# Memory keys and values computed ahead of the first gate product instead of in the front stage

## The edit

The four products of the memory tokens leave `front`. Tokens and weights are loaded in the load stage, in the hardware queue, into parts of `uh` and `ul` that only the second group of `ffn1` uses; the tokens are turned beside the last four blocks; the products stand in one piece before the first gate product, and their results are stored both as the output and in a scratch tensor `mem_kv`, from which `front` loads them. The tokens are no longer normalised before they are turned: the factor of a row is applied when the product is taken from PSUM. The subtraction that GpSimd did for `Rights` (operand 7) goes to VectorE, in all uses of `Rights`.

```diff
 load_tokens, sync:
             for b in range(TB):
                 sp.dma_start(tok[:, b, :], xp[:, b, :]).then_inc(tok_in[b], 16)
+            early.sync_tokens(sp)
...
             sp.dma_start(m.stream.raw[:, :, :], first).then_inc(m.raw_in, 16)
+            early.sync_weights(sp)
             sp.wait_ge(bias_taken, 1)
 load_tokens, tensor:
                 if half == 1:
                     spread_rstd(b)
+                    early.tensor_turn(pe, b)
+            early.tensor_turned(pe)
 load_tokens, scalar:
             for b in range(TB):
                 square(b + 1)
                 root(b)
+                early.scalar_gain(act, b)
             root(TB)
+            for t in range(2):
+                act.wait_ge(squared, TB + t)
+                early.scalar_square(act, t, junk[:, (TB + 1 + t) % 2, :])
+            early.scalar_root(act)
 load_tokens, vector, at its end:
+            early.vector_shift(dve)
+            early.vector_invert(dve)
 Rights.vector_steps:
         self.difference(dve, 6, 3, 5, j, self.combined)
+        self.difference(dve, 7, 3, 7, j, self.combined_gp)
...
-    def gpsimd(self, gp, j):
-        gp.wait_ge(self.combined, 3 * j + 1)
-        gp.wait_ge(self.gained_act, 2 * K2 * (j + 1))
-        self.difference(gp, 7, 3, 7, j, self.combined_gp)
 Rights.scalar_steps and vector_steps of the second group:
+        if early:
+            early.products_over(act, 3)
...
+        if early:
+            early.products_over(dve, 3)
...
+        if early:
+            early.products_over(dve, 4)
 ffn, tensor:
+            if early:
+                for n in range(len(early.PLACES)):
+                    early.tensor(pe, n)
             for q in range(SIDES):
                 for j in range(2):
+                    if early and group(q, j) == 1:
+                        pe.wait_ge(early.taken, 4)
 ffn, scalar, beside the seven steps of the first group:
+                if early and n == 3:
+                    early.scalar_take(act, 0)
+                if early and n >= 4:
+                    early.scalar_take(act, n - 3)
 ffn, gpsimd:
             lefts.gpsimd(gp, 0)
-            if not entry:
-                rights.gpsimd(gp, 0)
-            rights.gpsimd(gp, 1)
+            if early:
+                for t in range(2):
+                    early.gpsimd_store(gp, t)
 new class EarlyKeys:
+    PLACES = ((0, 0), (1, 0), (0, 1), (1, 1))
+    FIRST_BLOCK = TB - KD // 2
...
+    def sync_weights(self, sp):
+        for half in range(2):
+            for k in range(KD):
+                src = self.w_v[:, k, half * MEM_W:(half + 1) * MEM_W].rearrange("p (a c) -> p a c", c=MEM)
+                sp.dma_start(self.weights(half, k), src).then_inc(self.w_in[half], 16)
...
+    def tensor_turn(self, pe, b):
+        i = b - self.FIRST_BLOCK
+        if i < 0:
+            return
...
+        if i:
+            pe.wait_ge(self.gained, 2 * i)
+        for k in range(2):
+            for t in range(self.MT):
+                last = pe.transpose(self.m.ps[:, 7, k * MEM + t * P:k * MEM + (t + 1) * P],
+                                    self.tok[t][:, i, k * P:(k + 1) * P], self.m.ident[:, :])
+        last.then_inc(self.turned, 1)
...
+    def scalar_gain(self, act, b):
+        i = b - self.FIRST_BLOCK
+        if i < 0:
+            return
+        act.wait_ge(self.turned, i + 1)
+        for k in range(2 * i, 2 * i + 2):
+            act.activation(self.turned_m[k // K2][:, k % K2, :], self.m.ps[:, 7, k % 2 * MEM:(k % 2 + 1) * MEM], ACT.Copy,
+                           scale=self.m.gain[:, G_MEM * KD + k:G_MEM * KD + k + 1]).then_inc(self.gained, 1)
...
+    def tensor(self, pe, n):
+        half, t = self.PLACES[n]
+        pe.wait_ge(self.w_in[half], 16 * KD)
+        for k in range(KD):
+            last = pe.matmul(self.m.ps[:, self.FIRST_BANK + n, :], self.turned_m[k // K2][:, k % K2, t * P:(t + 1) * P],
+                             self.weights(half, k), start=k == 0, stop=k == KD - 1)
+        last.then_inc(self.done, 1)
...
+    def gpsimd_store(self, gp, t):
+        gp.wait_ge(self.taken, 2 * (t + 1))
+        for out in (self.out, self.m.mem_kv):
+            gp.dma_start(out[:, t, :].rearrange("p (a c) -> p a c", c=MEM), self.kv[t]).then_inc(self.stored[t], 16)
 MemoryKeys in front:
     def gpsimd(self, gp):
         gp.wait_ge(self.m.bias_stored, 16)
-        gp.dma_start(self.tok[:, :, :], self.mem_prompt.rearrange("a (t p) d -> p (a t) d", p=P)).then_inc(self.tok_in, 16)
-        gp.dma_start(self.w[:, :, :], self.w_v[:, :, 0:D // 2]).then_inc(self.w_arrived, 16)
...
+        gp.dma_start(self.k[:, :, :], self.m.mem_kv[:, :, 0:MEM_W]).then_inc(self.k_in, 16)
+        gp.dma_start(self.v, self.m.mem_kv[:, :, MEM_W:]).then_inc(self.v_in, 16)
...
     def tensor(self, pe, u):
-        if u == self.U_TURN:
-            pe.wait_ge(self.normed, self.MT)
-            for k in range(KD):
...
-        if u in self.PRODUCTS:
...
         if u == self.U_KT:
-            pe.wait_ge(self.taken, self.MT)
+            pe.wait_ge(self.k_in, 16)
```

More of the change, by code:

```diff
@@ L146, in vector_low, with load_tokens @@
                                  self.m.uh[:, k, chunk(c)].bitcast(F32), ALU.mult, ALU.subtract).then_inc(self.low, 1)
-def load_tokens(nc, m, i, gains, first):
+def load_tokens(nc, m, i, gains, first, early):
     with Stage(nc, "load") as st:
@@ L530, in difference, with scalar_steps @@
         engine.tensor_tensor(self.full(p, j), self.full(a, j), self.full(b, j), ALU.subtract).then_inc(done, 1)
-    def scalar_steps(self, act, j):
+    def scalar_steps(self, act, j, early=None):
+        if early:
+            early.all_stored(act, 0)
         self.scalar_gained(act, 4, 1, 0, j)
@@ L559, in scalar_steps, with vector_steps @@
         yield True
-    def vector_steps(self, dve, j):
+    def vector_steps(self, dve, j, early=None):
         self.vector_gained(dve, 5, 0, 0, j)
@@ L1340, in vector_all, with ffn @@
             self.scale(dve, b)
-def ffn(nc, m, name, which, w_gate, w_up, w_down, rest, next_norm, then, outputs=None, entry=None, block=None):
+def ffn(nc, m, name, which, w_gate, w_up, w_down, rest, next_norm, then, outputs=None, entry=None, block=None, early=None):
     with Stage(nc, name) as st:
@@ L1363, in ffn @@
         hid = st.sbuf("hid", [P, 2, 4, QW])
+        if early:
+            early.keep_rows(hid)
         rights = entry.rights if entry else Rights(st, m, which)
@@ L1515, in _ @@
                 for j in range(2):
-                    prepare = rights.scalar_steps(act, 1) if q == 0 and j == 0 else None
+                    prepare = rights.scalar_steps(act, 1, early) if q == 0 and j == 0 else None
                     for n in range(ALL):
@@ L1566, in take @@
                     add(0, 2, 1)
+                if n == 3 and early and group(q, j) == 1:
+                    early.all_stored(dve, 1)
                 if n == 3 and i and not up:
@@ L1595, in _ @@
                 for j in range(2):
-                    prepare = rights.vector_steps(dve, 1) if q == 0 and j == 0 else None
+                    prepare = rights.vector_steps(dve, 1, early) if q == 0 and j == 0 else None
                     for n in range(ALL):
@@ L1667, in _ @@
                     pieces.gpsimd(gp, q // 2)
+            if early:
+                for t in range(2):
+                    early.all_stored(gp, t)
             if seam:
@@ L1847, in front @@
         beside = st.sbuf("beside", [P, BESIDE_SIZE])
-        first, second, third = (Space(beside, BESIDE_SIZE) for _ in range(3))
+        second, third = (Space(beside, BESIDE_SIZE) for _ in range(2))
         outer = Space(m.outer, OUTER_SIZE)
@@ L1853, in front @@
         qkv = [qkv_even, Space(m.outer, OUTER_SIZE).tile(6, SEQ), qkv_even]
-        keys = MemoryKeys(st, m, first, i["mem_prompt"], i["w_mem_kv"], o["new_mem_kv_prompt"], kt, v)
+        keys = MemoryKeys(st, m, kt, v)
         jobs = MemoryJobs(st, m, second, keys, q, kt, v, i["cache_mem_kv"])
@@ L1862, in front @@
         main = Product(st, m, w_in, None, pairs, then, banks=NCH)
+        keys.queries_taken = (main.taken, main.banks + UNITS * PAIR_G[0])
         rest.front_space(st)
@@ L1922, in sides @@
             def sides(u):
-                if u < U_JOBS:
-                    keys.vector(dve, u)
                 if u >= U_JOBS:
@@ L2227, in soft, with __init__, quarter, weights @@
         dve.tensor_scalar(self.neg[:, :], top, -1.0, None, ALU.mult).then_inc(self.negated, 1)
+class EarlyKeys:
+    MT = MEM // P
+    PLACES = ((0, 0), (1, 0), (0, 1), (1, 1))
+    FIRST_BLOCK = TB - KD // 2
+    FIRST_BANK = 4
+    def __init__(self, st, m, mem_prompt, w_mem_kv, new_mem_kv):
+        self.m = m
+        self.mem = mem_prompt.rearrange("a (t p) d -> p (a t) d", p=P)
+        self.w_v = w_mem_kv.rearrange("a (k p) f -> p (a k) f", p=P)
+        self.out = new_mem_kv.rearrange("a n (t p) c h e -> p (a n t) (c h e)", p=P)
```

(129 more changed lines are left out.)

## The program it belongs to

```python
def rms_norm(x, g):
    xf = x.astype(jnp.float32)
    xf = xf * lax.rsqrt(jnp.mean(xf * xf, axis=-1, keepdims=True) + EPS)
    return xf.astype(x.dtype) * g

def memory_kv(mem, g_mem_l, w_mem_kv_l):      # mem (1, 256, 1024), w (1024, 1024)
    n = mem.shape[0]
    return (rms_norm(mem, g_mem_l) @ w_mem_kv_l).reshape(n, MEM_LEN, 2, MEM_HEADS, MEM_HEAD_DIM)
...
    x = ffn_half(x, g_ffn1[l], w1_gate[l], w1_up[l], w1_down[l])
    u = rms_norm(x, g_mix[l])
    qkv, z, qm, gates = split_proj(u, w_in[l])
    a_out, b_out, c_out, states = mix_fn(qkv, z, qm)      # mix_fn calls memory_kv and mem_attend
    x = x + merge(a_out.astype(dt), b_out.astype(dt), c_out.astype(dt), gates,
                  w_oa[l], w_ob[l], w_oc[l], w_out[l])
    x = ffn_half(x, g_ffn2[l], w2_gate[l], w2_up[l], w2_down[l])
```

## Where the time went without the edit

| what | value |
|---|---|
| time, median of 3 | 2409.1 us |
| the profiled execution's own time | 2408.92 us |
| its span in the trace | 2405.9 us |
| PE (TensorE) busy | 2323.4 us, 97% |
| DVE (VectorE) busy | 1574.4 us, 65% |
| ACT (ScalarE) busy | 909.8 us, 38% |
| POOL (GpSimd) busy | 734.9 us, 31% |
| PE busy of 10 us, in the four windows from 40 to 80 us | 1.67, 7.25, 7.10, 7.49 |
| matmuls in the same windows | 9, 35, 40, 61 |
| granted clock of PE in the same windows | 0.67, 0.67, 0.73, 1.00 |
| DMA in the window 10 to 20 us | 339 GB/s |
| PE busy of 10 us, each of the six windows from 760 to 820 us | 10.00 |

### Profiler output for the unedited kernel

How to read it: one execution, slowest core, us unless ns; L and a number is a source line. 1 busy time by engine, 2 the same in 40 slices (tenths; PEclk the granted TensorE clock), 3 DMA queues, 4 the chain that set the end, 5 groups by cost and what they waited for, 6 DMA issues and landing times.

```text
span 2405.9 us, 42981 instructions
## 1 busy us (share of the span) xinstructions
PE 2323.4 (97%) x17413; PEld 2271.4 (94%) x17413; DVE 1574.4 (65%) x2540; ACT 909.8 (38%) x1877; POOL 734.9 (31%) x633
## 2 busy tenths in 40 slices
PE   4899999999999999999899999999699999999998
PEld 4899999999998899999899999999699999999998
DVE  7888787865674374544364644467888888876554
ACT  5433333344552242323332222135534343334443
POOL 1566666630011121001200200014466666650000
PEclk7999999999999999999999999999999999999999
DMA  3444444486652452122342623124344444558663
GB/s 124 147 154 153 150 158 159 156 275 219 201 179 88 176 201 64 36 63 69 107 144 72 182 92 132 45 71 137 120 149 161 155 159 150 168 169 285 218 216 115
DMA packets 241109, 350.09 MB, mean 146 GB/s; under 512 B 12269, under 2 KB 173037, under 8 KB 240272
## 3 DMA queue, kind: packets, MB, share of 16 engines
q1 hardware_dynamic: 227888, 295.28, 38.0%
q0 software_dynamic: 13024, 52.07, 6.5%
HBM read 247.69 MB, written 99.61 MB: 144 GB/s over the span
## 4 chain that ended last, share of the span: by engine, by line
PE 38%; DVE 5%; DMA 2%; issue 2%; ACT 2%; POOL 1%; SPq 0%; DVEq 0%; ACTq 0%
PE ps L423 6%; PE ps L424 6%; PE ps L425 6%; PE ps L1457 4%; PE ps L1458 3%; PE ps L1459 3%; PE ps L861 2%; PE ps L863 2%; PE ps L862 2%; DVE ffn_lefts_l L669 1%; DMA stream_raw<-in_w_up 1%; DVE ffn_hid L1563 1%; DVE ffn_part L1556 1%; DMA ffn_right_raw<-ffn_rows 0%; POOL ffn_sums L652 0%
## 5 line engine op out<-in xcount | busy, mean ns | idle before, releaser
L423 PE MATMUL ps<-uh,stream_high 128*128 128x352 f32 (+1 forms) x1392 | 457.7, 329 | 9.0 <-DVEq L3022 7.1
L424 PE MATMUL ps<-uh,stream_low 128*128 128x352 f32 (+1 forms) x1392 | 446.3, 321 | 0.0
L425 PE MATMUL ps<-ul,stream_high 128*128 128x352 f32 (+1 forms) x1392 | 444.6, 319 | 0.0
L861 PE MATMUL ps<-ffn_right_h,ffn_left_h 128*128 128x258 f32 x1144 | 323.5, 283 | 2.9 <-DVE outer L900 1.9
L863 PE MATMUL ps<-ffn_right_l,ffn_left_h 128*128 128x258 f32 x1144 | 322.7, 282 | 0.0
L862 PE MATMUL ps<-ffn_right_h,ffn_left_l 128*128 128x258 f32 x1144 | 322.5, 282 | 0.0
L423 PEld LDWEIGHTS ps<-uh,stream_high 128*128 128x128 f32 x1392 | 262.7, 189 | 19.3 <-issue 16.5
L424 PEld LDWEIGHTS ps<-uh,stream_low 128*128 128x128 f32 x1392 | 262.7, 189 | 1.7 <-issue 1.0
L425 PEld LDWEIGHTS ps<-ul,stream_high 128*128 128x128 f32 x1392 | 262.6, 189 | 0.0
L1483 ACT ACTIVATE ffn_part<-ps 128x258 f32<-128x258 f32 x264 | 101.7, 385 | 380.7 <-PE ps L1459 315.9
L861 PEld LDWEIGHTS ps<-ffn_right_h,ffn_left_h 128*128 128x128 f32 x1144 | 216.4, 189 | 4.2 <-DVE ffn_right_l L890 3.3
(11 more groups left out here) (384 smaller groups left out, 6106.7 us busy)
## 6 DMA issues: line engine op xcount, KB each, us to landing
ffn_right_raw<-ffn_rows SPq DMA_DIRECT2D x143, 258.0 KB, 3.3
stream_raw<-in_w_in SPq DMA_DIRECT2D x25, 1024.0 KB, 5.5
ffn_rows<-ffn_hid SPq DMA_DIRECT2D x44, 516.0 KB, 5.5
stream_raw<-in_w_gate SPq DMA_DIRECT2D x22, 1024.0 KB, 5.4
stream_raw<-in_w_up SPq DMA_DIRECT2D x22, 1024.0 KB, 5.4
ffn_left_raw<-ffn_cols SPq DMA_DIRECT2D x88, 256.0 KB, 3.1
ffn_left_raw<-in_w_down SPq DMA_DIRECT2D x55, 256.0 KB, 2.9
ffn_rows<-x SPq DMA_DIRECT2D x22, 516.0 KB, 4.9
```

What stands on the lines that cost most here:

```text
L423: pe.matmul(out, w_high, a_high, start=first, stop=False)
L424: pe.matmul(out, w_low, a_high, start=False, stop=False)
L425: return pe.matmul(out, w_high, a_low, start=False, stop=last)
L861: pe.matmul(out, w_h, a_h, start=opens and p == 0, stop=False, skip_group_check=True)
```

## Expected

TensorE was taken to bound the front stage, while at the start matmuls wait for VectorE and ScalarE. From 2409.1 us, 30 us gained and 10 us given back made 2389 us, range 2378 to 2401.

## Timing with the edit

Faster: a run takes 0.55% less time than it did.

The changed kernel takes 2395.49 us (median of 4 runs, 2392.89 to 2399.67) against 2409.11 us; the ratio is 0.9945, with a 95% interval of 0.9928 to 0.9962. That is 13.6 us or 0.55% faster. The profiled execution took 2399.67 us, the longest of the four, with a span of 2397.9 us (before: 2405.9). So its trace shows only 8.0 of the 13.6 us.

The account below looks back on a forecast made before the run.

Parts of the forecast that it names:

- 30 us gained in the front stage: Front stage: removing 28.1 us of key and value products and 2.0 us of transposes from busy TensorE shortens the kernel.
- 10 us given back at the start: Start, first feed-forward step: the moved work makes the kernel reach 99 us where it was at 90, 9 to 10 us.
- A longer load stage that hands over near 39 us, by its blocks and by the weights: Load stage: slower last four blocks, and bias rows queued behind 4 MB of weights (12 us), both end near 39 us.
- The products end near 71 us: Start: 28 us of products begin near 39 us at the lower clock, costing some 5 us, and end near 71.
- The rival, products at the lower clock throughout and 2417 us: Start: products stay at the lower clock throughout, 28 us more, kernel 2417 us; chance of slower 0.04.
- The 225 matmuls that the kernel before does from 30 to 90 us follow behind the products in 26 to 30 us: Start, behind the products: 225 matmuls take 26 to 30 us as second-group operands wait for VectorE, reaching 99 us.
- Moving one subtraction from GpSimd to VectorE, worth about 1 us either way: Operand preparation: one subtraction moves from GpSimd to VectorE, costing or gaining about 1 us.

## Review

### Why the prediction was nearly right

The prediction was 2389 us, from 30 us gained in the front stage and 10 us given back at the start. The measured 2395.49 us lies inside the range of 2378 to 2401, on its slow side; the gain was 13.6 us where 20 were forecast.

**The main cause.** The front stage is bound by TensorE, and the four products and their turns leave it. Its stretch (from the issue of the second weight block of the input projection to that of the first block of the output projection) became 25.8 and 27.8 us shorter in two traces of the changed kernel. That this is the products' own worth was tested on the kernel before: with 24.6 us of them left out of its front stage it took 25.3 us less. The start of the kernel, up to the issue of the third weight block, gives half of it back, 14.1 us in both traces. By the medians 13.6 us stay, by the two traces 8.0 and 11.8. Both terms missed to the slow side, by 2 to 4 us each.

**The gain of 30 us in the front stage.** The mechanism held, the size nearly: 28.1 us of products and 2.0 us of turns were on the path, and 26 to 28 us were seen. About 2 us of the rest go with the clock at the entry of the front stage, told below.

**A longer load stage that hands over near 39 us, by its blocks and by the weights.** It handed over to the first feed-forward step at 38.13 instead of 29.42, 8.7 us later (37.06 in the second trace). The time was right partly by luck. A block took 3.5 us and not the 4 us of the forecast, and ScalarE idled 4.07 us for the first turned memory tokens, whose load arrived late; the forecast had no such wait. The weights were in by about 35 us (DMA busy share 1.09 from 32 to 34 us, 0.26 from 34 to 36), so that the store of the bias rows, issued at 36.17, did not queue behind them. With the memory tokens loaded earlier and their gains applied a block later, the load stage was shorter and the store did queue: ScalarE then waited 4.53 us for it.

**The products end near 71 us.** They ended near 67 us, as the clock rose soon: the granted clock was 0.72 from 30 to 40 us and 0.94 from 40 to 50. The 64 records took 29.9 us of busy time, against 28.1 in the front stage at the full clock. The rival, products at the lower clock throughout and 2417 us, did not happen.

**The 225 matmuls that the kernel before does from 30 to 90 us follow behind the products in 26 to 30 us.** This is the step that failed in size. They took some 37: from the first gate product at 66.76 on, 198 begin by 100 us, and the 225th between 103 and 104 (forecast: 99). I had seen that the second group's operands wait for VectorE, and had allowed up to 4 us for it. I had not followed the order inside ScalarE. It must take the last of the four key and value products and the first gate product before it prepares the operands of the feed-forward step's second group, and VectorE waits for these. VectorE so stood idle for 6.71 us (1.13 before), and its chain from the first addition to the issue of the third weight block takes 29.5 us, as much with most products left out. With two preparation steps moved ahead of those takes, that idle time fell to 1.13 us, the issue came 6.5 us earlier, and the kernel took 2385.9 us (9.6 us less, of which 3 us lie behind the start and are not explained). With seven eighths of the products left out the issue came 6.1 us earlier: the 28 us of products cost 6 us at the start, and the longer load stage the other 8.

**Moving one subtraction from GpSimd to VectorE, worth about 1 us either way.** It gained 1.0 us in the second group: from VectorE's first addition to the third weight block it was 30.5 us before (57.78 to 88.30), and 29.5 in the changed kernel (72.93 to 102.41). The trace shows where. Before, GpSimd's subtraction ran for 3.42 us from 61.84, and VectorE's three operations beside it took 5.82 us; in the changed kernel VectorE does four of them alone in 4.79 us.

**What the forecast did not have.** In the down projection of the first feed-forward step (from the issue of the input projection's first weight block to that of its second), the two traces have 4.1 and 2.2 us more than before. All five traces of kernels with the whole products at the start have 2.2 to 4.1 us more there; the changed kernel with seven eighths of the products left out has 0.1 us less. The waits of TensorE in that stretch are short and spread (in the first trace 4.5 us of the weight loads' waits are for VectorE's low parts of `ffn_right_l`, 0.6 before; 2.6 in the second trace). No experiment isolated their cause, and it stays open.

### What to carry to other kernels

Work taken from a stage that TensorE bounds was worth nearly its full duration (26 to 30 of 30 us); the same work put where TensorE waits is not free for that reason, as the engines that it waits for may themselves wait in program order behind the moved work's results. Before moving work into a gap, follow each preparing engine's own instruction order through it, and put whatever does not need the new result ahead of the wait for it. Compare traces at instants that both have (here the issues of weight blocks): two kernels that differ by 6 us at such an instant are told apart, while totals that vary by 7 us between runs leave it open.

### What the hardware showed beyond that

On entering the front stage TensorE waits about 2 us for VectorE's sequencer in every kernel (1.9 us before, 2.0 to 2.1 after). Before, the granted clock stayed at 1.00 behind this gap. In the first trace after, it did not; windows of 5 us of TensorE alone (busy (x), PEclk, DMA share, GB/s):

```profile
750.00:755.00 5.00, 2.94 (x20) 0.96 0.12 24
755.00:760.00 5.00, 5.00 (x24) 0.70 1.03 322
760.00:765.00 5.00, 5.00 (x32) 1.00 1.15 478
```

and with the memory tokens loaded earlier and their gains applied a block later, around the same gap:

```profile
740.00:745.00 5.00, 4.38 (x37) 1.00 0.00 0
745.00:750.00 5.00, 3.59 (x22) 1.00 0.54 151
750.00:755.00 5.00, 5.00 (x31) 1.00 1.09 368
```

With the clock at 0.70, 24 matmuls began in 5 us where 31 or 32 do at 1.00. The clock fell behind this gap in both traces of the changed kernel (0.70 and 0.71), with seven eighths of the products left out at its start (0.66), and with the earlier tokens and the preparation ahead together (0.76). In these four the front stage is 25.8 to 27.9 us shorter than before. The clock stayed at 1.00 with either of those two edits alone, and in these two the front stage is 29.4 and 30.0 us shorter. So behind the same gap, in the same code, the clock falls or does not. What goes with it is about 2 us: TensorE's busy time in the front stage is 802.5 to 803.4 us in the four traces and 800.7 and 801.0 us in the two; the rest of the difference is in TensorE's waits, 8.2 to 10.1 us in all six. The Trainium skill, "TensorE: Matmul & The Clock Gate", section "What's actually happening", says that the number of matmuls that run at the lower clock at a kernel's start varies from run to run of one kernel. At this gap no run here shows that for one kernel, as both traces of the changed kernel have the fall; the start of the first feed-forward step does, where the same products took 29.9 us of busy time in one trace and 30.9 in the other.

The 32 products of the memory tokens, in plain float32 with 512 columns, appear in the front stage of the kernel before as 64 records, two for each product, 28.1 us in all at the full clock. The Trainium skill, "FP8 and Floating Point Precision", section "TensorE Precision Notes", has four passes through the array for true float32. 28.1 us for 32 products is 0.88 us for one. A matmul of split operands with 258 columns took 0.116 us at the full clock (86 in 10 us, from 90 to 100 us in the kernel before), which scaled to 512 columns is an estimated 0.23 us. The float32 product takes 3.8 times that, which agrees with four passes.
